# An encoder layer on eight cores: V of all heads in one 512-column pass at the front, own tokens taken from the convolution's input, dummy matmuls at two places, late gates moved

## The diff under test

- V of all four heads is made in one pass directly behind the convolution: for each of 8 token tiles, 8 x 3 matmuls of 512 columns, from two weight blocks laid out as rows x 512. The second V half in the attention's tail goes away; gates 4 and 5 and the value products of heads 2 and 3 close up.
- Gates and branches 0 and 1 follow V in a row; the count and place of the splits change, and the two extra high-part buffers (which lie on the keys' place) stay in use until the first query block.
- x comes in tiles of 128 tokens, the first of which (the core's own) is no longer loaded but taken out of `xc`. The loads of the other 7 stand behind the second V block. `xc` comes in one transfer of 0.52 MB and the first weight block in two halves, where both were in four pieces before.
- Ten plain fp32 matmuls of 128 columns on the identity are issued before the convolution, and ten more before the transposes of x1 behind the first layer norm. Their results are not used.
- The scores of mixer B run the four high matmuls first and the four low ones behind them. The ring's first growth comes one branch later, and some small loads change their queue and place.

```diff
 FF_STEPS = D_FF // FF_COLS
-X_PIECES = 4
-X_COLS = TOKENS // X_PIECES
-FIRST_PIECES = 4
+X_TILES = TOKENS // OWN
+FIRST_PIECES = 2
+WARM_UP = 10
+WARM_NORM = 10
...
-        for w, name in enumerate(("cc", "cu", "cb")):
+        do(("x", 0))
+        for name, w, part in (("cc", 0, 0), ("cc", 0, 1), ("cu", 1, 0), ("cu", 1, 1)):
+            take((name, part), split=False)
+            do(("conv", w, part))
+            leave((name, part))
+        for part in range(2):
+            take(("cb", part), split=False)
+        for part in range(2):
+            take(("v", part))
+        do(("conv", 2, 0))
+        leave(("cb", 0))
+        splits(2)
+        do(("conv", 2, 1))
+        leave(("cb", 1))
+        for j in range(KT):
+            if j < KT - 1:
+                do(("x", j + 1))
+            do(("v", j))
+            if j == 4:
+                do(("prepare",))
+                splits(1)
+        for part in range(2):
+            leave(("v", part))
+        splits(2)
+        for u in range(2):
             for part in range(2):
-                take((name, part), split=False)
-                if w == 2 and part:
-                    splits(1)
-                do(("conv", w, part))
-                leave((name, part))
-            if w == 1:
-                do(("x", 0))
-        take(("v", 0))
-        do(("x", 1))
-        values(0, 0, 2)
-        do(("x", 2))
-        values(0, 2, 4)
-        do(("x", 3))
-        for j in range(4, KT):
-            values(0, j, j + 1)
+                gate(u, part)
+                splits(2 - part)
+            open_gate(u)
+            branch(u)
             splits(1)
-        leave(("v", 0))
-        splits()
-        for part in range(2):
-            gate(0, part)
-            if part:
-                open_gate(0)
-                los()
-            his()
-        los()
-        branch(0)
-        his(1)
-        do(("merge", 0))
-        los()
-        for part in range(2):
-            gate(1, part)
-            if part:
-                open_gate(1)
-            splits()
-        branch(1)
-        do(("merge", 1))
-        splits()
+            do(("merge", u))
         for w, name in enumerate(("qa", "qb")):
             for part in range(2):
                 take((name, part))
                 do(("q", w, part))
                 leave((name, part))
+                if w == part == 0:
+                    self.away, self.gone = True, self.hi_steps
+                    self.queue = [(n, name) for n, name in self.queue if n < SPLIT_BUFFERS]
                 if part:
                     do(("qkeep", w))
-                splits()
-        do(("abias",), ("prepare",), ("qturn", 0))
+                splits(2 if w == part == 0 else 1)
+        do(("qturn", 0))
         take(("kva",))
         do(("kva",), ("qturn", 1))
         leave(("kva",))
-        splits()
+        splits(1)
+        do(("abias",))
         keys(0, 0)
         do(("vaturn",), ("ascores",))
         keys(0, 1)
         do(("aturn",))
+        splits(1)
         keys(1, 0)
         do(("avalue",))
         keys(1, 1)
         do(("yaturn",), ("bscores", 0))
-        splits()
+        splits(1)
         keys(2, 0)
         do(("bmix", 0), ("bscores", 1))
         gate(2, 0)
-        splits()
+        splits(1)
         keys(2, 1)
...
-        gate(3, 1)
         self.away = False
         self.queue += [(SPLIT_BUFFERS + n, None) for n in range(MORE)]
+        gate(3, 1)
         do(("gbias", 3))
         los()
-        take(("v", 1))
-        values(1, 0, 1)
+        his(1)
         do(("bturn", 2), ("weights", 2), ("bmix", 3))
+        los()
+        gate(4, 0)
         his(1)
-        values(1, 1, 2)
-        do(("sigmoid", 3))
+        do(("bvalue", 2))
         los()
-        values(1, 2, 3)
-        do(("bturn", 3))
-        values(1, 3, 4)
-        splits(1)
-        gate(4, 0)
-        splits(1)
-        values(1, 4, 6)
-        splits(1)
-        values(1, 6, KT)
-        leave(("v", 1))
+        do(("bturn", 3), ("weights", 3), ("sigmoid", 3), ("sqrt",))
         his(1)
-        do(("bvalue", 2), ("weights", 3), ("sqrt",))
+        gate(4, 1)
+        do(("gbias", 4))
         los()
-        gate(4, 1)
-        do(("gbias", 4), ("bvalue", 3), ("rms",))
+        do(("bvalue", 3), ("rms",))
         his(1)
         los()
         gate(5, 0)
         do(("ybturn",))
         his(1)
-        do(("sigmoid", 4))
+        los()
         gate(5, 1)
-        do(("gbias", 5))
+        do(("sigmoid", 4), ("gbias", 5), ("sigmoid", 5))
+        his(1)
         los()
-        his(1)
-        do(("sigmoid", 5))
         branch(3)
         do(("merge", 3))
+        his(1)
         los()
-        his(1)
...
-RING_GROWS = {AT["branch", 4]: range(RING, RING + EARLY),
+RING_GROWS = {AT["branch", 5]: range(RING, RING + EARLY),
               AT["gate", 5, 0] + RING + EARLY: range(RING + EARLY, RING + EARLY + MORE)}
...
             for n in range(FIRST_PIECES):
-                kts = slice(KT // FIRST_PIECES * n, KT // FIRST_PIECES * (n + 1))
                 cols = slice(BLOCK // FIRST_PIECES * n, BLOCK // FIRST_PIECES * (n + 1))
-                sp.dma_start(xc[:, kts, :], x_conv[:, kts, :]).then_inc(first_landed[n], 16)
                 sp.dma_start(raw[0][:, cols], weights[0][:, cols]).then_inc(first_landed[n], 16)
             for b in range(len(BLOCKS)):
                 if b:
                     load_block(b)
-                if b == AT["cu", 1]:
-                    load_x(0)
-                elif b == AT["v", 0]:
-                    load_x(1)
-                    load_x(2)
-                elif b == AT["v", 0] + 1:
-                    load_x(3)
-                elif b == AT["v", 0] + 2:
+                if b == 1:
+                    sp.dma_start(taps_in[:, :, :], taps).then_inc(taps_landed, 16)
+                elif b == 2:
+                    sp.dma_start(hidden_in[:, :], hidden.partition_broadcast(PART)).then_inc(hidden_landed, 16)
+                elif b == AT["v", 1]:
+                    for j in range(1, 4):
+                        load_x(j)
                     sp.dma_start(lam_in[:, :, :].rearrange("p a b -> p (a b)"), lambdas.partition_broadcast(PART))\
                       .then_inc(small_landed, 16)
                     sp.dma_start(sink_in[:, :], sink.partition_broadcast(PART)).then_inc(small_landed, 16)
                     sp.dma_start(gain_in[:, :], subln_g).then_inc(small_landed, 16)
+                    for j in range(4, X_TILES):
+                        load_x(j)
...
                     sp.wait_ge(b_logits, 2 * B_HEADS)
                     sp.dma_start(x_res[:, :], x_own).then_inc(x_res_landed, 16)
                 elif b == AT["out", 0, 0]:
-                    sp.wait_ge(v_summed, KT - 1 + 4)
+                    sp.wait_ge(block_used, used(("k", 1)))
...
+        LAST_IN_KEYS = BLOCKS[SPLITS[max(s for s in range(SCRIPT.gone) if SCRIPT.hi_buffer[s] == SPLIT_BUFFERS + MORE - 1)]]
...
-                    p, = a
-                    act.wait_ge(x_landed[p], 16)
-                    for kts in (slice(0, KT // 2), slice(KT // 2, KT)):
-                        act.activation(x_hi[:, p, kts, :], x_raw[:, p, kts, :], ACT.Copy).then_inc(x_hi_made, 1)
...
+                    j, = a
+                    if j:
+                        act.wait_ge(x_landed[j - 1], 16)
+                        act.activation(x_hi[:, j, :, :], x_raw[:, j, :, :], ACT.Copy).then_inc(x_hi_made, 1)
+                    else:
+                        act.wait_ge(first_landed[0], 32)
+                        act.activation(x_hi[:, 0, :, :], xc[:, :, HALO:HALO + OWN], ACT.Copy).then_inc(x_hi_made, 1)
...
-                    part, j = a
-                    cols = slice(2 * PART * part, 2 * PART * part + 2 * PART)
+                    j, = a
                     if j == KT - 1:
-                        act.wait_ge(block_used, used(("v", part)))
+                        act.wait_ge(block_used, used(("v", 1)))
                     else:
-                        act.wait_ge(v_summed, (KT - 1) * part + j + 1)
-                    act.activation(values[:, j, cols], value_sums(part, j), ACT.Copy).then_inc(v_copied, 1)
+                        act.wait_ge(v_summed, j + 1)
+                    act.activation(values[:, j, :], value_sums(j), ACT.Copy).then_inc(v_copied, 1)
                 elif k == "prepare":
...
-                    dve.wait_ge(block_used, used(("branch", 1)))
+                    dve.wait_ge(block_used, used(LAST_IN_KEYS))
...
+            def warm(sums, times):
+                for _ in range(times):
+                    pe.matmul(sums, ident[:, :], ident[:, :], start=True, stop=True)
             def turn(sums, tiles):
                 for n, tile in enumerate(tiles):
                     ins = pe.transpose(sums[:, PART * n:PART * n + PART], tile, ident[:, :])
                 return ins
+            pe.wait_ge(made, 4)
+            warm(pair[3][:, HALF:HALF + PART], WARM_UP)
```

(145 more changed lines are left out.)

4 lines of the change are left out of this document (2 added, 2 removed).

## The program it belongs to

```python
proj = x @ w_in                      # 1024 -> qa 512, ka 128, va 128, qb 512, kb 512, vb 512, cb 512, cc 512, cu 512
y_a = window_sink_attention(qa, ka, va, sink)          # 8 heads, window of 2 chunks of 64
y_b = differential_attention(qb, kb, vb, lam, subln_g) # 4 heads, two softmax maps each; o = (p0 - lam * p1) @ v
y_c = cb * causal_conv3(cc * cu)
gates = sigmoid(x @ w_gate + b_gate)                   # 1024 -> 3 x 1024
merged = gates[0] * (y_a @ w_branch[0]) + gates[1] * (y_b @ w_branch[1]) + gates[2] * (y_c @ w_branch[2])
x = layer_norm(ALPHA * x + merged @ w_out)
gate, up = split(x @ w_ffn_in)                         # 1024 -> 2 x 2816
x = layer_norm(ALPHA * x + (silu(gate) * up) @ w_ffn_down)
```

## The kernel as it stood

| stretch, us | TensorE busy | VectorE busy | ScalarE busy | granted clock | DMA GB/s |
|---|---|---|---|---|---|
| 0 to 10 | 2.92 | 1.50 | 1.28 | 1.00 | 135 |
| 10 to 20 | 6.44 | 0.00 | 0.45 | 0.83 | 322 |
| 19 to 21 (within) | 2.00 | 0.00 | 0.00 | 0.50 | 348 |
| 60 to 120, summed | 52.74 | 41.24 | 38.52 | 1.00 | |
| 130 to 200, summed | 70.00 | 46.71 | 43.23 | 1.00 | |
| 240 to 250 | 6.87 | 9.04 | 5.96 | 0.93 | 375 |
| 250 to 255 | 5.00 | 5.00 | 4.78 | 0.80 | 310 |
| 290 to 330 | 40.00 | 35.26 | 31.06 | 1.00 | 339 |
| whole span | 322.6 | 238.9 | 206.5 | 0.981 | 238 |

### Its profile

One profiled execution on the slowest core, in us unless ns is written; L12 is line 12 of the kernel. 1 busy time (PEld: TensorE's weight loads), 2 busy tenths in 40 slices (PEclk: granted clock), 3 DMA queues, 4 the chain that ended last, 5 costly groups with the idle time before them and its releaser, 6 DMA issues.

```text
span 350.4 us, 4741 instructions; the slowest of 8 cores (342.6 to 350.4 us)
## 1 busy us (share of the span) xinstructions
PE 322.6 (92%) x1866; PEld 280.1 (80%) x1866; DVE 238.9 (68%) x328; ACT 206.5 (59%) x298; POOL 5.3 (2%) x17
## 2 busy tenths in 40 slices
PE   1599999979699899999999999998899999999992
PEld 1599999758497787787879999887688888888881
DVE  1006748487588325776697343999999888888866
ACT  1002557475666713492888537969598777777620
POOL 2000010000000000000000000000000000000000
PEclk9969999999999999999999999999899999999998
DMA  5999969999992003133458765999999999999401
GB/s 132 297 346 334 348 222 269 282 302 284 293 348 104 0 2 120 28 114 129 137 225 232 231 229 169 321 322 347 397 294 319 351 346 343 352 345 353 182 2 60
DMA packets 13894, 83.31 MB, mean 238 GB/s; under 512 B 2096, under 2 KB 2736, under 8 KB 4528
## 3 DMA queue, kind: packets, MB, share of 16 engines
q1 hardware_dynamic: 13104, 81.41, 68.8%
q0 software_dynamic: 480, 1.57, 2.7%
q10 hardware_dynamic: 288, 0.01, 0.0%
HBM read 82.47 MB, written 0.52 MB: 237 GB/s over the span
## 4 chain that ended last, share of the span: by engine, by line
PE 73%; DMA 16%; DVE 6%; ACT 2%; SPq 1%; issue 1%; DVEq 0%
PE pair L1307 20%; PE pair L1309 19%; PE pair L1308 19%; DMA raw<-weights 16%; PE pair L1352 6%; PE pair L1331 3%; PE pair L1505 2%; DVE w_lo L1088 2%; PE pair L1479 1%; ACT a_prob L923 1%; PE pair L1441 1%; PE pair L1483 1%; ACT w_hi L854 1%; SPq L779 1%; DVE qb_lo L1143 0%
## 5 line engine op out<-in xcount | busy, mean ns | idle before, releaser
L1088 DVE TENSOR_TENSOR w_lo<-raw,w_hi 128x1024 fp32r<-128x1024 f32 (+1 forms) x130 | 149.8, 1202 | 35.0 <-ACT w_hi L854 34.7
L854 ACT ACTIVATE w_hi<-raw 128x1024 fp32r<-128x1024 f32 (+1 forms) x130 | 128.0, 1038 | 22.5 <-DMA raw<-weights 12.7
L1307 PE MATMUL pair<-w_hi,x_hi 128*128 128x512 f32 (+1 forms) x280 | 97.6, 349 | 4.7 <-DVE sig L1248 3.0
L1308 PE MATMUL pair<-w_lo,x_hi 128*128 128x512 f32 (+1 forms) x280 | 96.1, 343 | 0.0
L1309 PE MATMUL pair<-w_hi,x_lo 128*128 128x512 f32 (+1 forms) x280 | 96.0, 343 | 0.0
L1307 PEld LDWEIGHTS pair<-w_hi,x_hi 128*128 128x128 f32 x280 | 53.4, 191 | 12.0 <-DVE sig L1248 3.4
L1309 PEld LDWEIGHTS pair<-w_hi,x_lo 128*128 128x128 f32 x280 | 53.4, 191 | 6.3
L1308 PEld LDWEIGHTS pair<-w_lo,x_hi 128*128 128x128 f32 x280 | 53.4, 191 | 5.3
L1352 PE MATMUL pair<-xc,raw 128*128 128x130 f32 (+1 forms) x192 | 27.8, 316 | 10.6 <-DMA raw<-weights 10.6
L1352 PEld LDWEIGHTS pair<-xc,raw 128*128 128x128 f32 x192 | 27.1, 230 | 11.1 <-DMA raw<-weights 11.1
L1307 PE MATMUL pair<-x_hi,w_hi 128*128 128x512 f32 (+1 forms) x80 | 30.1, 376 | 1.4 <-DVE w_lo L1088 1.4
(11 more groups left out here) (164 smaller groups left out, 350.4 us busy)
## 6 DMA issues: line engine op xcount, KB each, us to landing
raw<-weights SPq DMA_DIRECT2D x69, 1024.0 KB, 11.0
x_raw<-x_all SPq DMA_DIRECT2D x4, 1024.0 KB, 23.3
norm_in<-norms SPq DMA_DIRECT2D x4, 512.0 KB, 10.6
unit_bias<-gate_bias POOLq DMA_DIRECT2D x6, 256.0 KB, 9.2
raw<-weights SPq DMA_DIRECT2D x4, 256.0 KB, 6.6
xc<-x_conv SPq DMA_DIRECT2D x4, 130.0 KB, 5.1
x_res<-x_own SPq DMA_DIRECT2D x1, 512.0 KB, 9.0
out<-y SPq DMA_DIRECT2D x2, 256.0 KB, 2.0
```

The costliest lines, as they stand in the source:

```text
L854: act.activation(hi[:, cols], raw[slot(b)][:, cols], ACT.Copy).then_inc(split_hi, 1)
L1088: dve.tensor_tensor(w_lo[slot(b)][:, cols], raw[slot(b)][:, cols], f32(hi[:, cols]), ALU.subtract)\
L1307: pe.matmul(sums, stat_hi, mov_hi, start=first, stop=False)
L1308: pe.matmul(sums, stat_hi, mov_lo, start=False, stop=False)
```

## Measured

Run time went up by 2.2%.

The kernel after is slower: its four runs took 361.27, 361.57, 362.26 and 372.62 us, median 361.91. A fourth run of the kernel before took 390.19 us. The ratio to the kernel before is 1.0222, with a 95% interval of 1.0172 to 1.0273: that it is slower is clear, whether by more than 2% is not. The forecast was 349.5 us, with 342.5 to 356 us as its range. The profiled execution spans 359.4 us on the core shown here (core 4), and 354.9 to 360.1 us over the eight cores.

The account below looks back on a forecast made before the run. TensorE was taken to bound the kernel, busy 322.6 of 350.4 us. The terms summed as 354.6 - 2.5 - 1.5 - 4 - 1 + 4 = 349.6 us, stated as 349.5, range 342.5 to 356 us.

Parts of the forecast that it names:

- the step on waits: TensorE's waits: 4 us given back between 60 and 120 us, against 4 us of new waits in the attention's tail.
- V's issue cost: V's matmuls on TensorE: 46.1 us before, 43.6 us with 512 columns each, so 2.5 us less.
- The front: Convolution ahead of V: half clock costs some 3 us, loads stay the limit until about 17 us; 1.5 us gained.
- The gates behind V: 60 to 120 us: TensorE idles 7.3 us with DMA at its limit; long V lets four blocks pile up, 4 us back.
- The tail: Attention's tail: without V's second half, softmax, splits and sigmoids press against less matmul work; 4 us of new waits.
- The dummies at the norm: Layer norm: dummy matmuls against a clock of 0.80 at 250 to 255 us; 1 us gained.
- The strongest way to a slower end: Attention's tail: about half of 22 us returns as waits, other gains halved: 362 us; slower by over 2% given 0.07.

## Review

### Why the prediction was wrong

The forecast was 349.5 us; the kernel measured 361.9, 2.2% slower than before. What the change takes from TensorE's work per matmul was read right. What failed is the step on waits. The 4 us that it gave back behind V came out as 4.4 us lost. For the tail it charged 4 us, where 3.1 us of the kind it meant appeared; but it had no term for what the moved splits cost behind that, another 4.0 us around the merges and 3.8 us at the layer norm. (Differences between the kernels, here and below, are of medians over eight cores where no core is named.)

**The main cause.** TensorE waits for VectorE at three places where the script's order puts weight splits ahead of what TensorE needs next, or makes a needed split too late: the gate bias sum behind V, a merge, and the first feed-forward weights at the layer norm. V as an unbroken pass need not cost this: with V left as it is and only four steps moved (two splits made during V, the gate bias sums ahead of a split, one split behind a merge, one high part made earlier) the median span of undisturbed cores (mean granted clock 0.965 or more) fell from 357.0 to 347.4 us, with the kernel before at 346.0. These 9.6 us are most of the 10 to 11 us that the change lost by the same measure.

**V's issue cost: right per matmul, not for the pass.** The forecast was 2.5 us less, from 0.12 us for a matmul of 256 columns and 0.227 for one of 512. V's matmuls do start 0.23 us apart. The Trainium skill's page "TensorE: Matmul & The Clock Gate", section "Back-to-back issue gap", gives columns / 2.4 GHz plus 2.5 ns for a single warm matmul, which would be 109 and 216 ns, and 131 ns for one of 512 columns in a stream. Both measured figures are about 11 ns above the formula and the wide one is far above the 131 ns, so each wide matmul saves 13 ns here and not the formula's 2.5, and the measurement decides. Yet V as a whole took 46.1 us in place of the 43.6 of the forecast, about what its two halves had taken: on one core, waits of 0.37 us for its weights' low part and 1.11 us for an x tile's low part are 1.5 us of the 2.5 us between the two.

**The front: right direction.** The forecast was 1.5 us gained before V. V started at 31.7 to 35.4 us, before at 33.9 to 38.5, which is 2.2 us between the medians and 4.0 us against the core that the forecast was read from. That core of the kernel before had the half clock in the convolution; four of the eight did not. The dummies had no share that shows: without them V started at 32.8 and 32.6 us and the time stayed (356.8 against 357.0 us). Which of the changed first loads gives the gain was not separated.

**The gates behind V: the failed step.** The forecast took TensorE's idle time between 60 and 120 us for a shortage of weights, which the long V pass would cure, and gave 4 us back. The shortage was there: the longest single wait in that stretch, 2.97 us, was for gate 0's bias sum, which stood behind a split whose high part had waited 2.18 us for its load. And the pass did cure it. But the forecast did not ask when the waiting weights would be split. They were split all behind V, ahead of the sum: VectorE ran ten halves of `w_lo` from 81.8 us on, the bias sum came at 93.2, TensorE idled 5.04 us and then ran at half clock until about 99 us. The stretch from V's last tile to the query transposes took 35.0 to 35.6 us (before 28.9 to 32.8). Moving the sum ahead of one block's split alone made it 31.1 to 33.5 us; with two splits made during V as well it was 29.0 to 31.1 us. The Trainium skill states in the same page, section "Architectural detail: the array is 16× 32×32, not 1× 128×128", that ScalarE and VectorE are strictly first in, first out. The trace agrees: the sum's input was ready at about 86 us, and it ran only behind the tenth half.

**The tail: the charged cost right in size, the rest left out.** The forecast charged 4 us, because V's second half no longer hides VectorE's work. That part was 3.1 us of waits between head 0's and yb's transposes, and 21.8 us of filler matmuls in its place cost 18.1 us, so the cover was worth 3 to 4 us. What the forecast missed stands behind it and has another reason. Merged's first transposes waited 2.3 us because a weight split stood ahead of the merge, with about 1.6 us of half clock behind it on six of eight cores. With the fillers in place that wait was still 2.0 us; moving the split removed it (8.7 us from yb's to merged's transposes, as before, for 11.1), though 1 to 1.7 us came back at merged's second transposes. The low part of the first feed-forward block came only behind the norm: 3.3 us of wait and the half clock behind it, 18.8 us from x1's to h's first transposes for 14.5 to 15.5; one high part made earlier gave 14.5, and lost 1.1 to 1.6 us of that in the feed-forward. The ten feed-forward steps and the end lost 0.2 and 1.8 us more, with a wait of 0.88 us for `h_lo` at the end; this was not tested.

**The dummies at the norm: no gain.** The forecast gave them 1 us. They did shorten the first wait (0.31 us for 2.63), but the wait for `w_lo` came behind them, and x1's to h's transposes took 18.8 us with them and 18.8 to 18.9 without.

**The strongest way to a slower end.** The forecast's rival had the right sign and nearly the time (362 us; its own terms, half of 22 us and halved gains, add up to 361.1), but as half of V's 22 us coming back in the softmax. That share was 3 us, so the nearness of the number is luck.

**What stays open.** From the query transposes to head 0's the kernel after is 3.9 us quicker. Two waits that one core of the kernel before had there, 1.4 and 1.2 us, are gone; the rest, and the effect of the reordered scores, was not separated. The four moved steps were not tried on the kernel before. The kernel after was not run again beside the experiments, so the 9.6 us compare two sets of runs; the kernel before, in both, had medians of 346.9 and 346.0 us. With the four steps moved the change still gained nothing: 347.4 us against 346.0.

### What to carry to other kernels

When a change moves a long stretch of one engine's work, list for each engine what its order now puts ahead of the steps that others wait for; equal busy sums (VectorE 238.9 and 238.8 us here) say nothing of that. A wait on an engine that is itself busy is a matter of order: move the short step that is waited for ahead of the long ones that are not, before judging the restructuring. When a change cures late loads, ask where in the order the work on the loaded data then falls; here the cure turned a 3 us wait into one of 5. And a pipeline of preparatory steps that is one step short of lead pays at the next serial point, here 3.3 us at the layer norm.

### What the runs showed of the hardware

- Fp32r matmuls of 128 rows start 0.12 us apart with 256 columns and 0.227 us apart with 512, so two narrow ones cost 13 ns more than a wide one.
- Waits of 5.04 and 3.29 us were followed by a granted clock of 0.50 on all eight cores of the kernel after. One of 2.3 us was on six of them, and on the other two the clock stayed at 1.00 (7.4 to 7.6 us and 6.0 us for the same work behind it). In the convolution waits of 1.39, 0.94 and 1.76 us left the clock at 1.00 on one core, and waits of 3.63 and 3.57 us on two others were followed by 0.50.
- Ten plain fp32 matmuls on the identity ahead of the first weights, and ten ahead of the norm's transposes, changed the span of undisturbed cores by 0.2 us, within its spread.
